# The second block's two feed-forward stages: a fifth direct tile, a reordered switch, x stored by GpSimd, and a norm that writes its tokens

### What is the reference?

```python
def rmsnorm(x, g):
    xf = x.astype(jnp.float32)
    y = xf * lax.rsqrt(jnp.mean(xf * xf, axis=-1, keepdims=True) + EPS)
    return (y * g.astype(jnp.float32)).astype(x.dtype)

def swiglu(x, w_gate, w_up, w_down):
    return (jax.nn.silu(x @ w_gate) * (x @ w_up)) @ w_down

h = h + 0.5 * swiglu(rmsnorm(h, ffn1_norm[l]), ffn1_w_gate[l], ffn1_w_up[l], ffn1_w_down[l])
...
h = h + jnp.concatenate([o_a, o_b], axis=-1) @ w_out[l]
h = h + 0.5 * swiglu(rmsnorm(h, ffn2_norm[l]), ffn2_w_gate[l], ffn2_w_up[l], ffn2_w_down[l])
return h[:, N_META:]
```

### Which lines change?

The wide stage gets five direct pairs instead of four, and other banks for the combined products. In it the writing of normalized tokens moves from tiles 0 to 2 to tiles 2 to 4, and the turned sums to tiles 4 to 7. The last direct piece tells when the first half of its features is used, and the first quarter of x (a1) is split again from there; the weight sums s1 and the gate weights of the first combined tile are converted ahead of a1 and a2, and b2 comes after "later". The first combined tile's parts p1 and p2 have a buffer of their own, so that they don't overwrite the inverse root, and the last direct pair's hidden work comes later. GpSimd's queue stores x, where SyncE's did after the next stage's first loads. The norm ahead of the last stage is no longer a late root: it writes normalized tokens (y_at) and splits those, its sums are taken earlier, and the stage has neither the multiplications behind each product nor the second split at its switch.

```diff
-COMBINED = {"ffn1_0": 4, "ffn2_0": 4, "ffn1_1": 4, "ffn2_1": 4, "b2_ffn1": 4, "b2_ffn2": 4}
+COMBINED = {"ffn1_0": 4, "ffn2_0": 4, "ffn1_1": 4, "ffn2_1": 4, "b2_ffn1": 5, "b2_ffn2": 4}
...
-        def sp_store_x(u_next, done, cols):
-            sp_load(u_next + RAW_SLOTS - 1)
+        def pool_store_x(done, cols):
             told = signal("x_stored", range(KT), by=16)
             for k in range(KT):
-                sp.wait_ge(*done(k))
-                nc.sync.dma_start(t["x_kept"][k, :, cols], x[:, k, cols]).then_inc(*told.inc(k))
+                pool.wait_ge(*done(k))
+                nc.gpsimd.dma_start(t["x_kept"][k, :, cols], x[:, k, cols]).then_inc(
+                    *told.inc(k))
             return told
...
-                         h_low_pool, h_hi, h_lo, normed):
-                self.wide, self.normed = wide, normed
+                         h_low_pool, h_hi, h_lo, normed, normed_before):
+                self.wide, self.kept = wide, entry.kept
+                self.normed_before = normed_before
+                self.normed = normed if entry.late else entry.normed if entry.kept else None
...
-                if entry.late:
+                if entry.kept:
                     self.back = [signal(f"x_loaded{k}", [k], by=16) for k in range(KT)]
                     self.x_before = lambda k: self.back[k].at(k)
+                if entry.late:
                     self.made = signal("x_normed", (0, 1, 4, 5, 2, 3, 6, 7))
+                    self.direct_half = signal("x_direct_half", [0])
+                    self.first_parts = self.normed_before[:, 0:w], self.normed_before[:, w:2 * w]
                     self.new_high = signal("x_new_high", ("a1", "a2", "b2"))
                     self.new_low = signal("x_new_low", ("a1", "a2", "b2"))
-                else:
+                if not entry.kept:
                     self.rebuilt = signal("x_rebuilt", range(KT))
...
-                    self.p_banks, self.q_bank, self.r_banks = [0, 2, 3], 5, [4, 1]
+                    self.p_banks, self.q_bank, self.r_banks = [4, 0, 1], 3, [2, 5]
...
-                return self.normed if self.entry.late else x
+                return self.normed if self.kept else x
+            def part_of(self, name, f):
+                if name == "r":
+                    return self.part["r"][f % 2]
+                if self.entry.late and f == self.f0:
+                    return self.first_parts[("p1", "p2").index(name)]
+                return self.part[name]
...
-                return self.made.at(k) if self.entry.late else self.entry.x_done(k)
+                if self.entry.late:
+                    return self.made.at(k)
+                return self.entry.scaled.at((k, 1)) if self.kept else self.entry.x_done(k)
...
-            def act_renew(self):
-                act.wait_ge(*w_used.at(self.u_direct))
-                act.wait_ge(*self.made.at(KT - 1))
-                for name in ("a1", "a2", "b2"):
+            def act_renew(self, *names):
+                for name in names:
+                    act.wait_ge(*(self.direct_half.at(0) if name == "a1"
+                                  else w_used.at(self.u_direct)))
+                    act.wait_ge(*self.made.at(KT - 1))
                     raw, hi, _ = self.renewed(name)
                     nc.scalar.copy(hi, raw).then_inc(*self.new_high.inc(name))
...
-                if self.entry.late:
+                if self.kept:
                     act.wait_ge(*self.entry.x_stored.at(KT - 1))
...
+                    b, made = self.r_bank(f), "m5"
                 elif name == "p1":
                     if f > self.f0:
                         act.wait_ge(*self.joined.at(("gate_a", f - 1)))
-                    elif self.entry.late:
+                    if self.entry.late and f == self.f0 + 1:
                         act.wait_ge(*self.gated.at(self.f0 - 1))
-                    out, b, made = self.part["p1"], self.p_bank(f), "m1"
+                    b, made = self.p_bank(f), "m1"
                 else:
                     if f > self.f0:
                         act.wait_ge(*self.joined.at(("gate_b", f - 1)))
-                    out, b, made = self.part["p2"], self.p_bank(f), "m6"
+                    if self.entry.late and f == self.f0 + 1:
+                        act.wait_ge(*self.gated.at(self.f0 - 1))
+                    b, made = self.p_bank(f), "m6"
+                out = self.part_of(name, f)
                 act.wait_ge(*self.product_made.at((made, f)))
                 nc.scalar.copy(out, self.out(b)).then_inc(*self.copied.inc((name, f)))
...
-                if self.entry.late:
-                    self.act_renew()
+                late = self.entry.late
...
                     if first <= f <= last:
                         self.act_high("later", f)
+                        if late and f == first:
+                            self.act_renew("b2")
...
+                        if late and f < first:
+                            self.act_renew("a1", "a2")
...
                         self.dve_low("later", f)
+                        if f == first and self.entry.late:
+                            self.dve_renew("b2")
                         self.dve_sum("s3", f)
...
-                    if f == first and self.entry.late:
-                        hidden()
                     if first <= f <= last:
                         self.dve_join("gate_a", f)
                     if f < last:
                         self.dve_low("s1", f + 1)
-                        if f < first and self.entry.late:
-                            self.dve_renew("a1")
                         self.dve_low("gate", f + 1)
                         if f < first and self.entry.late:
-                            self.dve_renew("a2")
+                            self.dve_renew("a1", "a2")
                     elif f == last:
                         dve_split(u_down)
-                    if f == first and not self.entry.late:
+                    if f == first:
                         hidden()
                     elif f > first:
                         self.dve_first_half(f - 1)
                     if first <= f <= last:
                         self.dve_low("up", f)
-                    if f == first and self.entry.late:
-                        self.dve_renew("b2")
...
+            turned_at, cast_at, low_at = (1, 3), (1, 4), (2, 5)
+            if entry.late:
+                turned_at = cast_at = n_direct - 6, n_direct - 4
+                low_at = n_direct - 5, n_direct - 3
+            norm_at = range(n_direct - 8, n_direct - 5)
...
+                    parts = [None]
+                    if entry.late and i == n_direct - 1:
+                        parts = [range(HALF_K), range(HALF_K, KT)]
+                        pe_piece(u0 + i, outs_of(bank(i), wide), x_operand(entry, None), True,
+                                 True, parts[0]).then_inc(*half.direct_half.inc(0))
                     pe_piece(u0 + i, outs_of(bank(i), wide), x_operand(entry, None),
-                             True, True).then_inc(*w_used.inc(u0 + i))
+                             True, True, parts[-1]).then_inc(*w_used.inc(u0 + i))
                 def down_piece(m, p):
...
-                    if half and s in (1, 4):
-                        half.act_turned(s // 4)
+                    if s in cast_at:
+                        half.act_turned(cast_at.index(s))
...
                     dve_split(u0 + s + AHEAD)
-                    if entry.late and s in (0, 1, 2):
-                        half.dve_normed(*((0, 1, 4), (5, 2), (3, 6, 7))[s])
-                    if half and s == 1:
+                    if entry.late and s in norm_at:
+                        half.dve_normed(*((0, 1, 4), (5, 2), (3, 6, 7))[norm_at.index(s)])
+                    if s == turned_at[0]:
                         half.dve_turned(0)
-                    if half and s in (2, 5):
-                        half.dve_turned_low(s // 4)
+                    if s in low_at:
+                        half.dve_turned_low(low_at.index(s))
                     if prepare and s == 4:
                         prepare.dve(0)
                     if 2 <= s and s % 2 == 0:
                         dve_hidden(f - 1)
                     if 3 <= s and s % 2:
...
+        def normed_tokens(tag, n):
+            with ExitStack() as peek:
+                peek.enter_context(
+                    nc.sbuf_tensor("before_parts_" + tag, [P, (2 * FT - KT - 1) * n], F32))
+                parts = peek.enter_context(nc.sbuf_tensor("parts_" + tag, [P, n], F32))
+                return peek.enter_context(nc.sbuf_tensor("normed_" + tag, [P, KT, n], F32)), parts
         class Norm:
...
+            def y_at(self, k, c):
+                return self.y[k % 4][:, c]
...
-                if k >= 4:
+                if k >= 4 and not self.kept:
                     dve.wait_ge(*self.high.at((k - 4, part)))
                     dve.wait_ge(*self.low.at((k - 4, part)))
```

(136 more changed lines are left out.)

### What did one profiled run look like?

How to read it: one execution, slowest core, us unless ns; L and a number is a source line. 1 busy time by engine, 2 the same in 40 slices (tenths; PEclk the granted TensorE clock), 3 DMA queues, 4 the chain that set the end, 5 groups by cost and what they waited for, 6 DMA issues and landing times.

```text
span 3020.8 us, 48339 instructions
## 1 busy us (share of the span) xinstructions
PE 2932.4 (97%) x19518; PEld 2622.4 (87%) x19518; DVE 2005.3 (66%) x3138; ACT 1452.9 (48%) x2570; POOL 657.7 (22%) x567
## 2 busy tenths in 40 slices
PE   9999999999999999999999999789999899989999
PEld 8998877899988999886789988789998768769988
DVE  6884566788736886366598853878623866578842
ACT  5552376455514554266455532455423556545531
POOL 0122143302221113034311231112113222201200
PEclk9999999999999999999999999899999999999999
DMA  4333221133332233331213332223433111123342
GB/s 139 111 106 112 95 96 56 57 98 109 105 110 76 94 110 119 91 114 61 66 64 105 105 117 79 85 77 105 141 91 114 57 35 36 48 79 98 112 139 78
DMA packets 81150, 278.73 MB, mean 92 GB/s; under 512 B 9232, under 2 KB 9520, under 8 KB 80672
## 3 DMA queue, kind: packets, MB, share of 16 engines
q1 hardware_dynamic: 79056, 268.60, 28.2%
q0 software_dynamic: 1872, 7.04, 0.8%
HBM read 269.23 MB, written 6.37 MB: 91 GB/s over the span
## 4 chain that ended last, share of the span: by engine, by line
PE 85%; DVE 10%; ACT 3%; issue 2%; DMA 0%; SPq 0%; POOL 0%; DVEq 0%; ACTq 0%
PE psum L424 12%; PE psum L427 12%; PE psum L430 12%; PE psum L753 12%; PE psum L758 11%; PE psum L756 11%; PE psum L488 4%; PE psum L500 2%; DVE w_lo L891 1%; PE psum L443 1%; PE psum L447 1%; PE psum L1315 1%; PE psum L445 1%; PE psum L3464 1%; DVE z_sum L1472 1%
## 5 line engine op out<-in xcount | busy, mean ns | idle before, releaser
L377 DVE TENSOR_TENSOR w_lo<-w_raw,w_hi 128x1024 fp32r<-128x1024 f32 (+1 forms) x228 | 309.5, 1367 | 397.1 <-ACT w_hi L366 397.1
L366 ACT CAST w_hi<-w_raw 128x1024 fp32r<-128x1024 f32 (+1 forms) x274 | 275.5, 1011 | 568.5 <-PE psum L430 506.7
L753 PE MATMUL psum<-x_hi,w_hi 128*128 128x256 f32 (+1 forms) x1296 | 367.4, 283 | 4.4 <-DVE x_lo L686 4.4
L758 PE MATMUL psum<-x_lo,w_hi 128*128 128x256 f32 (+1 forms) x1296 | 366.5, 283 | 0.0
L756 PE MATMUL psum<-x_hi,w_lo 128*128 128x256 f32 (+1 forms) x1296 | 366.1, 282 | 0.0
L891 DVE TENSOR_TENSOR w_lo<-w_raw,w_hi 128x512 fp32r<-128x512 f32 (+1 forms) x324 | 312.8, 966 | 40.3 <-ACT w_hi L825 40.3
L825 ACT CAST w_hi<-w_raw 128x512 fp32r<-128x512 f32 (+1 forms) x324 | 240.0, 762 | 130.6 <-DVE w_raw L912 117.7
L424 PE MATMUL psum<-h_hi_ffn,w_hi 128*128 128x512 f32 (+1 forms) x792 | 296.5, 374 | 0.0
L424 PE MATMUL psum<-x_hi,w_hi 128*128 128x512 f32 (+1 forms) x784 | 283.6, 389 | 12.3 <-DVE hid L1217 6.4
L430 PE MATMUL psum<-h_lo_ffn,w_hi 128*128 128x512 f32 (+1 forms) x792 | 292.8, 370 | 0.0
L427 PE MATMUL psum<-h_hi_ffn,w_lo 128*128 128x512 f32 (+1 forms) x792 | 292.7, 370 | 0.0
(11 more groups left out here) (453 smaller groups left out, 7670.1 us busy)
## 6 DMA issues: line engine op xcount, KB each, us to landing
w_raw<-in_ffn_gu SPq DMA_DIRECT2D x176, 512.0 KB, 3.6
w_raw<-in_ffn_down SPq DMA_DIRECT2D x64, 512.0 KB, 3.6
w_raw<-in_w_in SPq DMA_DIRECT2D x44, 512.0 KB, 3.6
w_raw<-in_b_gate SPq DMA_DIRECT2D x44, 512.0 KB, 3.6
w_raw<-in_b_up SPq DMA_DIRECT2D x44, 512.0 KB, 3.5
w_raw<-in_b_down SPq DMA_DIRECT2D x32, 512.0 KB, 3.6
w_raw<-in_ffn_down SPq DMA_DIRECT2D x32, 384.0 KB, 3.1
w_raw<-in_b_in SPq DMA_DIRECT2D x24, 512.0 KB, 3.6
```

What stands on the lines that cost most here:

```text
L366: nc.scalar.copy(w_hi[s][:, 0:n], w_raw[r][:, 0:n]).then_inc(*w_high.inc(u))
L377: nc.vector.tensor_tensor(w_lo[s][:, 0:n], w_raw[r][:, 0:n], w_hi[s][:, 0:n].bitcast(F32), ALU.subtract).then_inc(*w_low_dve.inc(u))
L753: nc.tensor.matmul(self.out(b), w_h, hi, start=opens and k == 0, stop=False, skip_group_check=True)
L758: done = nc.tensor.matmul(self.out(b), w_h, lo, start=False, stop=k == HALF_K - 1, skip_group_check=True)
```

### How long did it take before?

| | |
|---|---|
| median of 3 runs | 3018.37 us (3017.77 to 3019.72) |
| the profiled execution's time; its span | 3022.28 us; 3020.8 us |
| TensorE busy | 2932.4 us (97%) |
| VectorE busy | 2005.3 us (66%) |
| ScalarE busy | 1452.9 us (48%) |
| GpSimd busy | 657.7 us (22%) |
| mean DMA rate | 92 GB/s |
| share of the chain that ended last: TensorE, VectorE, ScalarE, issue | 85%, 10%, 3%, 2% |

### Faster or slower?

New time over old: 0.9883, so faster.

The changed kernel takes 2983.35 us (median of 4 executions, 2982.47 to 2985.00) where the kernel before took 3018.71 us (median of 4, 3017.77 to 3019.72) on the same chip: 35.4 us less, a ratio of 0.9883 with a 95% interval of 0.9866 to 0.9901. The forecast was 2990 us, between 2979 and 3003.

What follows compares the result with a forecast made beforehand. It took both stages as TensorE-bound except at openings and switches, with 36.1 us idle on the path. Removing 33 us (5 of it clock) and adding 1.5 and 3 gave about 28 us less: 2990 us, 8 in 10 between 2979 and 3003.

Steps and rivals of the forecast that it cites:

- The last stage: Last stage, opening and switch: dropping all of the late root removes about 14 of 16.3 us of TensorE idle time.
- The wide stage's opening: Wide stage's first tiles: the opening wait, about 9 us, goes as normalizing moves two tiles later.
- The wide stage's switch: Wide stage, direct to seven-product tiles: half of 10.1 us goes, half of x split again earlier, the rest after first weights.
- The clock: TensorE's granted clock in the idle stretches of both stages: 5 us of gain counted.
- bound of 2.0 + 3.2 + 3.5 us for the clock: Most that granted clocks of 0.81, 0.77 and 0.66 could cost on work in the three idle stretches of both stages.
- 1.5 us for the fifth direct tile: Wide stage: added cost, as a fifth direct tile takes 96 matmuls instead of 84.
- 3 us of waits at the last stage's start: Last stage: added cost; it needs normalized tokens, and VectorE has a scaling and a subtraction per piece instead of one operation.
- Stores of x off the path: Both stages: storing x from GpSimd was claimed to lie off the path; no time was assigned.
- the sum: Whole kernel: 33 us removed, with 1.5 us and 3 us added, gives a gain of about 28 us.
- 28 us of idle time: Both stages, removals without the clock: about 14 us in the last stage, 9 at the wide opening, half of 10.1 at its switch.

### Why was the prediction right, and where it was not?

The main cause of the 35.4 us is that TensorE no longer waits for VectorE and ScalarE at the beginning of the second block's two feed-forward stages and at their switches to seven-product (combined) tiles. Its idle time there fell from 36.7 to 8.0 us: 28.7 us less. Three parts of the change carry that. With the late root alone put back ahead of the last stage the kernel took 2995.2 us, 11.8 us more than the changed kernel's 2983.35 us. With the old order of work alone put back at the wide stage's switch it took 2992.6 us, 9.3 us more. With the turned sums (the sums of token quarters for the combined tiles, with their splitting) put back at tiles 1 and 3 of the wide stage it took 2990.9 us, 7.4 us more than the 2983.50 us with only normalizing put back. These sum to 28.5 us, though parts put back one at a time need not add up. The rest is mostly that the last stage gains from the new order and placing even where its late root stays: there it took 6.3 us less than before in the traces. No kernel with the last stage's part alone on the kernel before was run, so its 20.1 us is a difference of traces.

**The last stage: 14 us of idle time removed, all by dropping the late root.** Right in size and in the main by the mechanism named. The trace shows 15.0 us: the wait of 7.5 us for the first weight sums is gone, because x_hi holds normalized tokens from the beginning and need not be split again at the switch; with the late root alone put back a wait of 7.3 us returned. But that kernel idled 11.0 us in this stage, not 16.3, so the norm carried 9.6 us of the 15.0, and the other 5.4 us came from the new order and placing, which the prediction counted for the wide stage only.

**The wide stage's opening: about 9 us, as normalizing moves two tiles later.** This is the step that failed. The size nearly held: TensorE idled 6.4 us less in the opening, and its next wait, in the direct tiles, went from 3.2 to 2.3 us, 7.3 us in all. The cause did not hold. With normalizing at tiles 0 to 2 again the kernel took 2983.50 us, the same as the change. The opening wait came back with 3.8 us, yet TensorE then ran from the second pair to the switch without idle time, where the changed kernel waits 2.3 us: up to the switch the two took 64.96 and 64.35 us. Moving normalizing later took 3.6 us off the opening and gave 2.9 back in the direct tiles, a cost that the prediction put at nothing. What carried the gain were the sums of token quarters, which the prediction left out of its reasons: in the kernel before they stood at tile 1, four operations of 0.70 us between normalizing and the first product times the root, with four casts of 0.62 us ahead of the next weights' split on ScalarE. With them put back as well the waits were 6.4 and 2.8 us again and the time rose by 7.4 us. The prediction's move was not idle all the same: the sums are made from the normalized tokens, so no order has normalizing late and these sums at tile 1, and none was run. The list of waits showed one long wait and named its last operation; the rows ahead of that operation held normalizing, the split of a weight tile and the sums, and I charged all of it to the first.

**The wide stage's switch: half of 10.1 us, by splitting half of x again earlier and the rest after the first weights.** Right in one of its two causes, and too low in worth. Half of x was not split earlier: ScalarE began at 1966.33 us, with the last direct matmuls under way, since the weights' conversions stand ahead in its order. What did the work is the order, weights first and the last direct pair's work later, and the first parts' own buffer; one run put these back together. Idle time in the first 26 us of combined tiles fell by 2.8 us, and the wait of 3.7 us just ahead of them to nothing; with the old order put back the waits of combined products were 9.9 us instead of 3.4 us, and the kernel 9.3 us slower. Together that is 6.5 us of idle time less, where 5 were forecast.

**The clock: 5 us.** Mis-sized by a factor of two; it gave 10 to 11 us, which is the gain of both stages and the fifth tile's 1.5 us, less the idle time. The granted clock is a share of TensorE's full speed. In the last stage's first 25 us of combined tiles TensorE had one of 0.75 before and 1.00 after, and began 114 matmuls against 200. The Trainium skill (TensorE: Matmul & The Clock Gate, Part 1) says that the clock has two levels, 1.2 and 2.4 GHz, and that idleness sends it to the lower one. The trace agrees: the fraction was 1.00 where TensorE was never idle for 204 us, 0.74 and 0.75 (means over a stretch) behind the switches where it had stood for 3.7 and 7.5 us, and 0.50 in the 4 us behind a wait of 3.2 us. The prediction's bound of 2.0 + 3.2 + 3.5 us for the clock was taken from stretches that ended too early. Before the change the 24 us between 1940 and 1964 us, in which TensorE was busy throughout, were granted only 0.87, and they stood in no term of it.

**Costs: 1.5 us for the fifth direct tile, 3 us of waits at the last stage's start.** The first is right as a count of matmuls, but with four tiles and normalizing at tiles 0 to 2 the kernel took 2986.3 us, against 2983.5 us with five: the tile gave back more than its matmuls cost. That the gain is the room between the extra pieces of VectorE's work is argued and not shown, as the sums and the banks moved with the tile. The second was too high. It was to come from VectorE, which does a scaling and a subtraction for each piece in the new norm. From the mixer's first matmul to the last stage's first direct matmul behind the opening group it is 369.62 us in both traces, and 368.1 us with the late root: at most 1.5 us. VectorE was busy for 17.36 of the 21.00 us behind 2626 us, and there was room for a scaling beside each subtraction.

**Stores of x off the path.** Right: with the stores in SyncE's queue again the kernel took 2983.34 us, against 2983.35 us.

So the sum came out 7 us short, 28 against 35.4 us: 5 to 6 us of clock and up to 3 us of a cost that did not come. That 28 us of idle time were forecast and 28.7 measured is partly luck, as the opening was taken 2 us too high and the switch and the last stage 2.5 us too low. The clock's share is counted from profiled executions, whose difference is 39.7 us, of which 1.9 us lie ahead of the change.

### What carries over to other kernels?

When an engine is late for its neighbour, list everything that stands in its program between its last wait and the awaited operation, and price each kind; then check how much slack the queue has later, since moving work only helps if it lands in slack and not in front of the next awaited result. At a change of phase, issue first what the first product of the new phase needs and let the rest follow while that product runs. A wait on TensorE cost more than its length here: 28.7 us of idle time had another 10 to 11 us of lower clock behind it, so price the clock over the stretch in which the fraction stays under 1.00 and not only over the stretch with the wait.

### What did the hardware show that I had not expected?

The lower clock reaches into work that has no gaps. Busy time by engine in the kernel before, for 24 us and for three pieces of it (TensorE's busy time is the second number, its granted clock the third from the end):

```profile
1940.00:1964.00 24.00, 24.00 (x175) 24.00 (x176) 16.08 (x23) 7.63 (x12) 0.00 (x0) 0.87 0.14 44
...
1940.00:1944.00 4.00, 4.00 (x19) 4.00 (x20) 2.62 (x4) 1.34 (x2) 0.00 (x0) 0.50 0.11 23
1944.00:1948.00 4.00, 4.00 (x27) 4.00 (x27) 2.40 (x4) 1.53 (x3) 0.00 (x0) 0.75 0.28 109
1948.00:1952.00 4.00, 4.00 (x35) 4.00 (x34) 3.88 (x6) 2.83 (x6) 0.00 (x0) 1.00 0.39 120
```

TensorE was busy for all of 24 us and began 175 matmuls, where 204 us of steady work hold 1680, which is 198 for 24 us. The waits that had gone before, 6.4 and 3.2 us, lie outside this stretch, but the second ended only at 1939.79 us. All of the loss stands right behind it: the clock was at its lower level (0.50) in the first 4 us, and at 1.00 from 1948 us on. With normalizing put back at tiles 0 to 2 in the changed kernel, where no such wait comes ahead, the same 24 us had a granted clock of 1.00 and 199 matmuls.

A reciprocal was far dearer than other operations of VectorE: 1.79 us for 128x264, where a subtraction with a scaling of 128x272 takes 0.49 us and a multiplication of 128x528, twice the columns of the reciprocal, 0.70 us. Both reciprocals stand ahead of the wide stage's first product times the root and are still there after the change.

The stores of x took 4.4 us to land (median of 16) from GpSimd's queue, in the changed kernel, and 2.1 us from SyncE's, in the kernel before. With the queue alone put back the time was the same.
